# RWKV scan: the next chunk's low-rank products moved to the head of the iteration, into other banks, and the decays one level sooner

## The edit

`p_lora` of the next chunk moves from behind level 3 to the head of the iteration, between `s_v` and the first `r_z`, and writes B[2] and B[3] in place of B[0] and B[1]. The adds and the tanh that follow it move to the head too. `p_cum` moves from behind `r_x` of level 4 to before it, and `p_dec` moves there from behind level 5. The exponential of the decays (`a_dec`) moves ahead of level 5, and `d_akk` moves from behind level 4 to behind level 2. Waits are changed to fit.

```diff
             def p_lora(c, s):
                 wait(pe, "lora_now", c, 1, 1)
-                wait(pe, "y_copied", c - 2, 2, 2)
-                if isinstance(c, int) and c == 1:
-                    wait(pe, "a_masked", 0, 4, 2)
+                wait(pe, "a_masked", c - 1, 4, 4)
...
-                        mm = pe.matmul(B[i][K[d], :], lnow[K[d], i, :], up[K[d], :], start=True, stop=True)
+                        mm = pe.matmul(B[2 + i][K[d], :], lnow[K[d], i, :], up[K[d], :], start=True, stop=True)
...
             def p_turn(c, s):
+                wait(pe, "y_copied", c - 2, 2, 2)
...
-            def s_u(c, s, more):
+            def s_u(c, s, more, prep=False):
...
+                if prep:
+                    wait(pe, "pre_done", c + 2, 2, 2)
...
                     s_v(c - 1, 1 - s, True)
+                if more:
+                    p_lora(c + 1, 1 - s)
                 r_z(c, s, 1)
...
                 r_x(c, s, 3)
-                if more:
-                    p_lora(c + 1, 1 - s)
                 r_z(c, s, 4)
-                r_x(c, s, 4)
                 if more:
                     p_cum(c + 1, 1 - s)
+                    p_dec(c + 1, 1 - s)
+                r_x(c, s, 4)
                 r_z(c, s, 5)
                 r_x(c, s, 5)
                 if more:
-                    p_dec(c + 1, 1 - s)
                     p_turn(c + 1, 1 - s)
...
             # ScalarE
                 if more:
                     a_lora(c + 1, 1 - s)
+                    a_th(c + 1, 1 - s)
...
                 a_level(c, s, 3)
-                if more:
-                    a_th(c + 1, 1 - s)
                 a_level(c, s, 4)
                 if more:
                     a_exp(c + 1, 1 - s)
+                    a_dec(c + 1, 1 - s)
                 a_level(c, s, 5)
                 if more:
-                    a_dec(c + 1, 1 - s)
                     a_turn(c + 1, 1 - s)
...
             # VectorE
-                    dve.tensor_tensor(th[:, i], B[i][:], wa0[:, i], ALU.add).then_inc(q["pre_done"], 1)
+                    dve.tensor_tensor(th[:, i], B[2 + i][:], wa0[:, i], ALU.add).then_inc(q["pre_done"], 1)
...
                 d_first(c, s)
+                if more:
+                    d_pre(c + 1, 1 - s)
                 d_level(c, s, 1)
...
                     d_unit(c + 1, 1 - s)
+                    d_akk(c + 1, 1 - s)
                 d_level(c, s, 3)
                 if state:
                     d_state(c - 1, 1 - s)
-                if more:
-                    d_pre(c + 1, 1 - s)
                 d_level(c, s, 4)
                 if more:
-                    d_akk(c + 1, 1 - s)
                     d_less(c + 1, 1 - s)
```

More of the change, by code:

```diff
@@ L942, in p_cum @@
                 wait(pe, "s_added", c - 2, 2, 2)
-                if isinstance(c, int) and c == 1:
-                    wait(pe, "a_masked", 0, 4, 4)
                 ready()
@@ L1095, in iteration @@
                 if state:
-                    s_u(c - 1, 1 - s, True)
+                    s_u(c - 1, 1 - s, True, more)
                 r_x(c, s, 2)
```

## The computation

```python
w_log = -softplus(-(w0 + tanh(wd) @ w_up)) - 0.5       # low rank, 64 -> 512
decay = exp(-exp(w_log))
a     = sigmoid(a0 + ad @ a_up)                        # low rank, 64 -> 512
kd    = k * (1 + (a - 1) * k_a);  kk = normalised k * k_k
# per token:  S = S * w - (S kk)(kk a)^T + v k^T ;  y = S r
```

## Where the time went without the edit

| | |
|---|---|
| time, median of 3 | 3031.09 us (3024.67 to 3033.69) |
| span of the profiled execution | 3037.6 us |
| PE busy | 2483.2 us (82%) |
| DVE busy | 1403.9 us (46%) |
| ACT busy | 776.0 us (26%) |
| POOL busy | 639.4 us (21%) |
| first and last start of L937 (`p_lora`) | 727.0 and 1400.4 us |

### One profiled run, no edit

One profiled execution on the slowest core, in us unless ns is written; L12 is line 12 of the kernel. 1 busy time (PEld: TensorE's weight loads), 2 busy tenths in 40 slices (PEclk: granted clock), 3 DMA queues, 4 the chain that ended last, 5 costly groups with the idle time before them and its releaser, 6 DMA issues. The chain is left out here.

```text
span 3037.6 us, 67888 instructions
## 1 busy us (share of the span) xinstructions
PE 2483.2 (82%) x24609; PEld 1337.1 (44%) x24610; DVE 1403.9 (46%) x2182; ACT 776.0 (26%) x1463; POOL 639.4 (21%) x630
## 2 busy tenths in 40 slices
PE   7899999844777877777477862999999999998955
PEld 2344555433666766667233331333333333333322
DVE  4455322475445555444477754333333333333346
ACT  0111111102333333333223220323223333322223
POOL 1000000043334333332224422100000010010053
PEclk8899999976999999999789885999999999999978
DMA  6344211202001111110754423667994379598677
GB/s 242 119 149 140 74 62 47 97 0 77 22 26 31 38 32 31 31 38 14 272 116 133 130 66 132 245 231 269 360 383 173 125 277 389 222 345 343 236 301 273
DMA packets 129020, 477.72 MB, mean 157 GB/s; under 512 B 15961, under 2 KB 48985, under 8 KB 108827
## 3 DMA queue, kind: packets, MB, share of 16 engines
q1 hardware_dynamic: 59018, 312.11, 28.9%
q0 software_dynamic: 27696, 101.56, 9.3%
q10 hardware_dynamic: 42080, 60.89, 5.3%
HBM read 383.71 MB, written 90.80 MB: 156 GB/s over the span
## 5 line engine op out<-in xcount | busy, mean ns | idle before, releaser
L2156 PE MATMUL ex_S<-ex_wgu,ex_xT 128*64 x1280 | 568.3, 597 | 8.4 <-DVE ex_wgu L2340 7.5
L336 PE MATMUL prj_acc<-early_hT,prj_w 128*128 128x512 f32 (+1 forms) x1024 | 412.2, 562 | 10.0 <-DVE early_hT L448 10.0
L2156 PEld LDWEIGHTS ex_S<-ex_wgu,ex_xT 128*64 128x64 f32 x1280 | 175.7, 138 | 374.0 <-issue 373.9
L2178 PE MATMUL ex_O<-ex_wd,ex_hidT 128*64 x640 | 301.8, 616 | 29.5 <-ACT ex_hidT L2216 23.4
L2180 PE MATMUL ex_O<-ex_wd,ex_hidT 128*64 128x512 f32 x640 | 302.2, 616 | 0.0
L2228 ACT COPY ex_wd<-ex_wd 128x2048 f32 x80 | 152.0, 1900 | 533.1 <-issue 457.9
L2158 PE MATMUL ex_S<-ex_wgu,ex_xT 128*64 128x512 f32 x640 | 287.1, 602 | 0.0
L336 PEld LDWEIGHTS prj_acc<-early_hT,prj_w 128*128 128x128 f32 x1024 | 193.5, 191 | 212.2 <-issue 196.2
L2158 PE MATMUL ex_S<-route_wgu,ex_xT 128*64 128x512 f32 x640 | 281.2, 592 | 0.0
L2357 DVE COPY ex_y<-ex_O 128x512 f32<-128x512 f32 x160 | 110.6, 692 | 251.2 <-PE ex_O L2180 251.2
L2118 POOL COPY ex_idx_now<-ex_idx 128x1 int32 (+1 forms) x81 | 15.5, 191 | 819.3 <-PE ex_T L2144 811.7
(11 more groups left out here) (403 smaller groups left out, 4522.9 us busy)
## 6 DMA issues: line engine op xcount, KB each, us to landing
ex_wgu<-in_w_e_gu SPq DMA_DIRECT2D x63, 2048.0 KB, 8.4
ex_wd<-in_w_e_down SPq DMA_DIRECT2D x63, 1024.0 KB, 9.9
eslots<-ex_y ACTq DMA_DIRECT2D x80, 512.0 KB, 7.7
prj_wa<-in_w_ada POOLq DMA_DIRECT2D x16, 1024.0 KB, 5.1
eslots<-mg_zf SPq DMA_DIRECT2D x32, 512.0 KB, 8.9
prj_w<-in_w_in SPq DMA_DIRECT2D x27, 512.0 KB, 3.3
sc_rk<-u SPq DMA_DIRECT2D x80, 128.0 KB, 2.8
mod_w<-in_w_ada SPq DMA_DIRECT2D x4, 2048.0 KB, 12.8
```

The costliest lines, as they stand in the source:

```text
L336: mm = pe.matmul(acc[s][:, b:b + tn], w[s][:, k, :], hT[:, k, t0:t0 + tn], start=(k == 0), stop=(k == KD - 1))
L2156: pe.matmul(S[s][0:C, :], xT[s][:, k, 0:C], wgu[:, bass.ds(n % GU, 1), k, :].rearrange("p o f -> p (o f)"), start=(k == 0), stop=(k == KD ...
L2178: pe.matmul(bank[0:C, :], hidT[:, k, 0:C], wd[:, bass.ds(n % DN, 1), k, at].rearrange("p o d -> p (o d)"), start=(k == 0), stop=(k == 1))
```

## A guess before measuring

The scan was taken as bound by latency, a chain crossing PE, VectorE and ScalarE. Head cost and rear gain summed to -0.6 to +0.2 us an iteration, times 19: -11 to +4, most likely -4, giving 3027 us, range 3012 to 3042.

## Measured

Run time stayed within half a per cent, down by 0.44%.

The changed kernel took 3022.45 us (median of 20 runs, 3012.14 to 3031.46) against 3035.73 us for the kernel before (20 runs, 3023.15 to 3046.57). The ratio is 0.9956, with a 95% interval from 0.9941 to 0.9971: faster by 0.44%, 13 us.

The account below looks back on a forecast made before the run.

Parts of the forecast that it names:

- the most likely outcome put at no change: Whole kernel: a time within 0.3% of the kernel before had chance 0.41, against 0.35 for faster and 0.24 for slower.
- the best case of its sum: Scan: the low end of the summed costs and gains, -0.6 us an iteration, -11 us over 19 iterations.
- The head has no gap for the products, 0.9 to 1.7 us: Head of the iteration: p_lora delays the first r_z by 1.7 us; net cost 0.9 to 1.7 us.
- Part of it comes back from PE's holes: Head, on PE: long matmuls ahead of s_old may close its 0.79 us hole and give back part of the cost.
- a lack of fetched instructions: s_old on PE: its 0.79 us hole looks like PE running out of fetched instructions after many small matmuls.
- The adds and the tanh run under `s_old` and cost little: Head: the adds, 1.29 us, and the tanh then run under s_old and should cost little.
- The rival that the tanh holds up ScalarE's copies behind `s_old`: Head: with the s_old hole staying or moving, some +0.7 us an iteration, 3044 us; chance of slower 0.24.
- The early `p_cum` and `p_dec` leave `r_x` of level 4 only 0.3 us sooner, and alpha comes 1.5 us sooner: Rear: p_cum (0.9 us) and p_dec (1.05 us) precede r_x of level 4, about 0.3 us sooner; alpha about 1.5 us sooner.
- The 0.95 us for which alpha waited on e_ex: Rear: the exponentials start right behind ScalarE's copies of level 4, so alpha's 0.95 us wait goes.
- All behind it keeps its length: Behind alpha, to the iteration's end: everything keeps its length, so no gain or cost there.

## Review

### Why the prediction was right, and which terms were off

The prediction was 3027 us, 4 us less than before, with the most likely outcome put at no change and 11 us as the best case of its sum. The kernel took 3022.45 us, inside the stated range of 3012 to 3042, and became 13 us faster (ratio 0.9956, 0.9941 to 0.9971). That is three times the forecast gain and a little beyond the sum's best case. The 3027 lies so near the measured time partly by luck: it was reckoned from a time before of 3031.09 us, the median of 3 runs, and 20 runs gave 3035.73 us. The stretch of the scan, taken from the first to the last chunk's preparation, shrank by 12.1 us, 0.64 us in each of 19 iterations.

**The main cause.** The low-rank products and the two adds that follow them stood in order between the masks of levels 3 and 4. PE ran the products before it could start `r_z` of level 4, and VectorE ran the adds before the mask, for which `r_x` of level 4 then waited 1.34 us. With both at the head, mask 3 to mask 4 takes 6.30 us instead of 8.87, and PE's waits for the level masks fell from 39.5 to 10.2 us over the scan. The head pays 1.50 us for it. With that move kept, and the cumulative sum and the decays back in their old places, the ratio was 0.9946 (0.9925 to 0.9967), the same as the changed kernel's within the intervals, and the scan stretch was 17.9 us shorter than before: all of the gain, and by the stretch more. How the gain divides between the products and the adds was not measured directly.

**The head has no gap for the products, 0.9 to 1.7 us: right.** First mask to mask 2 grew by 1.50 us. The products issue for 1.72 us, and a second copy of them added to the kernel before made that stretch 1.69 us longer and the program 0.91% slower.

**Part of it comes back from PE's holes: right in kind, and larger than one hole.** A hole is idle time of PE for which the profile shows nothing that it waited for. The one of 0.79 us in `s_old` closed, while 0.49 us opened ahead of `s_v`. Over the scan, `s_old` had a hole 13 times before and never after. All holes together, those at the start of `r_direct` apart, fell from 52.5 to 42.8 us, 0.5 us an iteration. That is almost as much as the net gain, and how much of the gain is theirs is not shown. With the products at the head cut to 2 columns, the holes in `s_old` were back (12 times, one of 0.64 us beside another of 1.03 us in `r_z` of level 2), and the full columns cost only 0.68 us an iteration, not 1.72. In the old place they had cost 1.10 us. Cut to 2 columns there, they left a new hole inside `r_x` of level 4 in 9 of 19 iterations, one of them of 0.85 us. What opens these holes is not shown; the prediction's reason, a lack of fetched instructions, fits that they stand in dense runs of small matmuls and close behind long ones, and no run tested it against another.

**The adds and the tanh run under `s_old` and cost little: only partly so.** The adds hold the mask of level 1 back, and `r_x` of level 1 waited 0.41 us for it. The rival that the tanh holds up ScalarE's copies behind `s_old` came true in kind: they started directly behind the tanh, some 0.9 us after the products that they copy were through. What that cost no run isolates; it lies inside the 1.50 us of the head.

**The early `p_cum` and `p_dec` leave `r_x` of level 4 only 0.3 us sooner, and alpha comes 1.5 us sooner: near enough.** Counted from mask 3, `r_x` of level 4 came 0.7 us sooner, and alpha 1.73 us (12.38 us instead of 14.11). The 0.95 us for which alpha waited on e_ex did not go whole: 0.30 us were left. What the prediction did not separate is that the two moved pieces pull opposite ways. With `p_dec` and the decays' exponential put back behind level 5, the kernel took 3009.75 us (ratio 0.9915, 0.9883 to 0.9948), and the scan stretch was 13.8 us shorter than the changed kernel's. `p_dec` is small, 1.05 us, and only the decays' exponential needs it; ahead of `r_x` it is paid, behind level 5 it had run while PE waited for alpha. `p_cum` ahead of `r_x` is worth 0.42 us an iteration. VectorE's sum that needs it stands in order ahead of mask 5, and with `p_cum` late, VectorE waited 2.24 us for it there.

**"All behind it keeps its length", behind alpha: the step that failed.** Alpha to the causal mask fell from 5.33 to 4.71 us, 0.62 us an iteration, and from there to the next first mask it rose by 0.27 us, so that 0.35 us are left of it. Alpha itself took 1.04 us before and 0.69 us after (medians over the chunks), which is 0.35 of the 0.62 us. Before, GpSimd multiplied kd into the bonus at that moment; with the tanh at the head it does so about 12 us earlier in the iteration. The rest comes from single iterations: in 7 of 19 the stretch took 5.6 to 6.4 us before, about 1 us above the others, and in only 1 of 19 after. No run isolates those. The fall of alpha came with the move of `p_lora`, the adds and the tanh: with the decays in their old places alpha took 0.69 us too. Of the rise at the end, 2.2 of 5.1 us lie in the four iterations that end with the hardware loop's return.

So in us an iteration, with the middle of the predicted head: the head was put at +1.3 and measured +1.5, the way from mask 3 to alpha at -1.5 and measured -1.7, and what lies behind alpha at nothing and measured -0.35. That makes -0.2 against -0.6, and the term put at nothing is most of the difference.

### What to carry to other kernels

In a loop bound by latency, price each piece by the link it stands in front of, on every engine that runs in order, the two adds on VectorE as well as the 512-column products on PE: the products' columns alone had cost 1.10 us in the old place, while the whole stretch there shrank by 2.57 us. When a block is moved, move only what something later hangs on: the cumulative sum ahead of `r_x` paid 0.42 us, and the decays' products, taken along though nothing needed them yet, cost 0.73 us. To price a move, cut the piece in its old place and in its new one; the net costs (1.10 and 0.68 us here) differ from the time that it issues (1.72 us).

### What the runs showed of the hardware

`d_akk`, a VectorE operation with two inputs in SBUF, took 0.69 us before and 1.57 us in each iteration of the changed kernel, where it runs against GpSimd's work on kd. From VectorE's timeline of the changed kernel, and from GpSimd's:

```profile
1181.76 1.58 DVE L1313 SCALAR_TENSOR_TENSOR sc_akk<-sc_th,sc_kk 128x512 f32<-128x512 f32 x1
```

```profile
1179.84 1.27 POOL L1262 TENSOR_TENSOR sc_kd<-sc_th,sc_kka 128x512 f32<-128x512 f32 x1
1181.18 1.60 POOL L1264 TENSOR_TENSOR sc_kd<-sc_kd,sc_krest 128x512 f32<-128x512 f32 x1
1182.87 1.59 POOL L1266 TENSOR_TENSOR sc_rrk<-sc_rrk,sc_kd 128x512 f32<-128x512 f32 x1
```

It starts inside the second of these operations and ends inside the third, and those take 1.60 and 1.59 us where the first, beside no such VectorE operation, takes 1.27. Put back behind the mask of level 4, `d_akk` took 0.68 us again, and the kernel's time stayed the same (3025.37 us). The Trainium skill's page "SBUF — State Buffer" (Who interferes with whom) says that a VectorE instruction with two SBUF inputs contends with a GpSimd instruction that reads SBUF. By that rule, the trace agrees.

PE's idle time that ends in "issue" is no fixed property of an instruction. In one window of 280 us, the kernel before had 5.6 us of it ahead of `s_old`'s products and 4.4 us ahead of `s_u`'s; neither shows among the changed kernel's waits in that window, while new holes stand elsewhere. The hardware loop's return has a long one. In the four iterations that end with it, the causal mask to the next first mask takes 6.9 to 7.5 us in the changed kernel, and about 3.0 us in the others of the loop. In the kernel before it was 5.4 to 7.1 us, and with a second copy of the products at the head 8.8 to 9.2 us. PE's timeline at one of them:

```profile
1167.59 0.48 PE L981 MATMUL sc_R<-sc_eye,sc_abi 64*64 64x64 f32 x4 [5.01 <-issue]
```

The Trainium skill's page "Runtime: NRT & Kernel Launch" (Instruction fetch mechanics) says that a taken branch to a target outside the fetched pages forces a fetch before execution can go on. The long hole at the loop's turn agrees with it. The same section holds that fetch is otherwise hidden behind the issue of instructions. The holes of 0.5 to 1.3 us inside straight-line code don't look like that, though no run here shows what they are.
